# Seven block products for eight in five turns of a feed-forward, with weight sums made on VectorE

**Profiler page.** The page is one execution under the profiler, slowest core; times in us unless marked ns, Lnnn a source line. Parts: engine busy times, 40 slices in busy tenths (PEclk is TensorE's granted clock), DMA queues, the critical chain, the costliest instruction groups (busy, mean ns, idle before and its releaser), DMA issues.

```text
span 2631.7 us, 32816 instructions
## 1 busy us (share of the span) xinstructions
PE 2582.3 (98%) x12114; PEld 2075.9 (79%) x12114; DVE 1551.1 (59%) x1701; ACT 1164.9 (44%) x1524; POOL 55.1 (2%) x88
## 2 busy tenths in 40 slices
PE   7999989999999999999999999999999999999998
PEld 3667766788888888888888888888888888888887
DVE  2456654777775555558655454556555555656566
ACT  2344554443434444444544455444444444444444
POOL 1010110000000000000000000000000000000000
PEclk9999999999999999999999999999999999999999
DMA  9967776667776555555655545566565555555553
GB/s 391 392 238 289 278 258 226 254 222 249 248 244 218 192 191 191 189 189 181 219 183 191 176 158 171 186 204 239 181 203 186 187 188 191 191 190 186 187 187 128
DMA packets 263685, 563.85 MB, mean 214 GB/s; under 512 B 9314, under 2 KB 13588, under 8 KB 262444
## 3 DMA queue, kind: packets, MB, share of 16 engines
q1 hardware_dynamic: 261264, 549.25, 61.5%
q0 software_dynamic: 1952, 11.27, 1.2%
q10 hardware_dynamic: 380, 2.13, 0.2%
HBM read 558.40 MB, written 4.21 MB: 214 GB/s over the span
## 4 chain that ended last, share of the span: by engine, by line
PE 84%; DVE 2%; ACT 1%; issue 0%; POOL 0%; DVEq 0%; ACTq 0%; POOLq 0%
PE acc L481 78%; PE bank L564 2%; PE bank L513 1%; DVE w_lo L1791 1%; PE acc L801 0%; PE acc L714 0%; PE acc L766 0%; PE bank L723 0%; PE acc L712 0%; PE bank L576 0%; PE acc L956 0%; PE acc L957 0%; DVE x_res L2346 0%; DVE wide L2342 0%; ACT w_hi L1229 0%
## 5 line engine op out<-in xcount | busy, mean ns | idle before, releaser
L1791 DVE TENSOR_TENSOR w_lo<-raw,w_hi 128x1024 fp32r<-128x1024 f32 x852 | 1037.3, 1224 | 827.8 <-ACT w_hi L1229 797.9
L1229 ACT ACTIVATE w_hi<-raw 128x1024 fp32r<-128x1024 f32 x852 | 900.8, 1060 | 1047.8 <-PE acc L481 945.7
L481 PE MATMUL acc<-w_hi,actT_hi 128*128 128x512 f32 (+1 forms) x2112 | 832.0, 394 | 2.6 <-DVE actT_lo L1928 1.6
L481 PE MATMUL acc<-w_hi,actT_lo 128*128 128x512 f32 (+1 forms) x2112 | 820.2, 388 | 0.0
L481 PE MATMUL acc<-w_lo,actT_hi 128*128 128x512 f32 (+1 forms) x2112 | 819.7, 388 | 0.0
L481 PE MATMUL acc<-w_hi,mixT_hi 128*128 128x512 f32 (+1 forms) x1256 | 493.8, 393 | 2.4 <-DVE mixT_lo L1918 2.1
L481 PE MATMUL acc<-w_hi,mixT_lo 128*128 128x512 f32 (+1 forms) x1256 | 488.5, 389 | 0.0
L481 PE MATMUL acc<-w_lo,mixT_hi 128*128 128x512 f32 (+1 forms) x1256 | 487.8, 388 | 0.0
L481 PEld LDWEIGHTS acc<-w_hi,actT_hi 128*128 128x128 f32 x2112 | 396.6, 188 | 107.4 <-issue 19.2
L481 PEld LDWEIGHTS acc<-w_hi,actT_lo 128*128 128x128 f32 x2112 | 396.4, 188 | 82.5
L481 PEld LDWEIGHTS acc<-w_lo,actT_hi 128*128 128x128 f32 x2112 | 396.8, 188 | 79.3 <-issue 1.0
(11 more groups left out here) (291 smaller groups left out, 1123.0 us busy)
## 6 DMA issues: line engine op xcount, KB each, us to landing
raw<-in_w_ff SPq DMA_DIRECT2D x128, 1024.0 KB, 5.0
raw<-in_w_in SPq DMA_DIRECT2D x108, 1024.0 KB, 5.2
raw<-in_w_ada SPq DMA_DIRECT2D x64, 1024.0 KB, 6.3
raw<-in_w_gate SPq DMA_DIRECT2D x44, 1024.0 KB, 5.1
raw<-in_w_up SPq DMA_DIRECT2D x44, 1024.0 KB, 5.2
raw<-in_w_down SPq DMA_DIRECT2D x44, 1024.0 KB, 5.0
early_mix<-in_w_ada SPq DMA_DIRECT2D x16, 1024.0 KB, 10.2
wide<-in_w_ada SPq DMA_DIRECT2D x16, 1024.0 KB, 8.9
```

The source lines that it names most:

```text
L481: last_mm = pe.matmul(acc[p][:, t, 0:width], act[x][:, k0 + c, t * P:(t + 1) * P], w[:, u % SPL, c * NW:c * NW + width], start=first and c ...
L1229: act.activation(w_hi[:, u % SPL, :], raw[:, ld % RAW, (u % DU) * 1024:(u % DU + 1) * 1024], ACT.Copy) \
L1791: dve.tensor_tensor(w_lo[:, u % SPL, :], raw[:, ld % RAW, (u % DU) * 1024:(u % DU + 1) * 1024], w_hi[:, u % SPL, :].bitcast(F32), ALU.subt ...
```

**Timings so far.**

| what | before |
|---|---|
| time, median of 3 runs | 2634.26 us |
| span of the profiled execution | 2631.7 us |
| TensorE busy | 2582.3 us (98%) |
| VectorE busy | 1551.1 us (59%) |
| ScalarE busy | 1164.9 us (44%) |
| matmuls | 12114 |
| share of the chain that ended last on TensorE | 84% |

**Task.**

```python
h2 = rms_norm(x, g_norm2[l]) * (1 + sc2) + sh2
ffn = (jax.nn.silu(h2 @ w_gate[l]) * (h2 @ w_up[l])) @ w_down[l]   # w_gate, w_up 2048 x 5632, w_down 5632 x 2048
x = x + gt2 * ffn
```

**Change tried.** Five of the feed-forward's turns (blocks 5 to 9 of gate and up) are rewritten. Gate and up of one block are computed together, in four steps of four chunks of 128 rows. Two chunks of a step stay as they were (eight products of 128x128 by 512). The other two chunks, by two token tiles, times gate and up, are a 2x2 by 2x2 block product and take seven products in place of eight. Its factors need sums: those of the activations are made once ahead of the turns (`mix_pair`), those of the weights (T1 to T4, 128x512 each) by VectorE in each step, from the raw gate and up buffers, and they are split into high and low parts as the weights are. A step has six slots in the rings of four in place of four units: two products, two, two, one, four, four. The sums of the next step are made after the split of the fourth slot, those of the first step ahead of its first split. `raw` buffers are released at the sixth slot (gate) and after the fifth (up) of a step, and gate and up loads alternate. The seven sums are put together on VectorE and ScalarE at the end of gate and up, and the down projection uses two other accumulators than before. The first turns keep their form (three in a loop and one written out).

```diff
+S_TURNS = 5
+S_STEPS = 4
+S_LOAD = len(GAPS) + 8 + 4 * 12
+S_SLOT = DU * S_LOAD
+S_SLOTS = 6 * S_STEPS + 8
+
+
+def slot_of(u):
+
+    if S_SLOT <= u < S_SLOT + S_TURNS * S_SLOTS:
+        turn_, r = divmod(u - S_SLOT, S_SLOTS)
+        first = S_LOAD + 12 * turn_
+        if r < 6 * S_STEPS:
+            j, q = divmod(r, 6)
+            gate, up = first + 2 * j, first + 2 * j + 1
+            return (("pair", gate, 1, up), ("sums", 1), ("sums", 0), ("quarter", up, 3), ("half", up, 0),
+                    ("half", gate, 0))[q]
+        return ("half", first + 8 + (r - 6 * S_STEPS) // DU, (r - 6 * S_STEPS) % DU)
+    if u >= S_SLOT:
+        u -= S_TURNS * (S_SLOTS - 12 * DU)
+    return ("half", u // DU, u % DU)
+
+
+def split_by(w):
+
+    if S_LOAD <= w < S_LOAD + 12 * S_TURNS:
+        turn_, r = divmod(w - S_LOAD, 12)
+        at = S_SLOT + S_SLOTS * turn_
+        if r < 2 * S_STEPS:
+            return at + 6 * (r // 2) + (6, 5)[r % 2]
+        return at + 6 * S_STEPS + DU * (r - 2 * S_STEPS + 1)
+    return DU * (w + 1) + (S_TURNS * (S_SLOTS - 12 * DU) if w >= S_LOAD else 0)
...
+        tsum = sb("tsum", [P, 2, UC * NW])
+        tmp = tsum[:, 0, :].rearrange("p (a n) -> p a n", a=2)
+        probs = tsum[:, 1, :].rearrange("p (a s) -> p a s", a=4)
         att = sb("att", [P, 6 * S])
         attw = att[:, 0:2 * S].rearrange("p (t s) -> p t s", t=TT)
         attT = att[:, 2 * S:4 * S].rearrange("p (t s) -> p t s", t=TT)
         ostg = att[:, 4 * S:5 * S].rearrange("p (t d) -> p t d", t=TT)
         pst = att[:, 5 * S:6 * S].rearrange("p (t d) -> p t d", t=TT)
         cc = att[:, 0:4 * (S + 2)].rearrange("p (k s) -> p k s", k=4)
+        pairT = att[:, 0:2 * S].rearrange("p (c s) -> p c s", c=2)
+        mixed = att[:, 2 * S:4 * S].rearrange("p (n s) -> p n s", n=4)
...
+            def product(dst, x, u, c, first, last):
+
+                for s, (k, w) in enumerate(((0, w_hi), (0, w_lo), (1, w_hi))):
+                    ins = pe.matmul(dst, x[k], w[:, u % SPL, c * NW:(c + 1) * NW], start=first and s == 0,
+                                    stop=last and s == 2)
+                return ins
+
+            def next_slot():
+
+                u = L.n["unit"]
+                pe.wait_ge(lo_ready, L.next("unit"))
+                return u
+
+            def strassen(n_):
+
+                tok = lambda k, t: [a[:, k, t * P:(t + 1) * P] for a in ACTT]
+                for j in range(S_STEPS):
+                    k0, k1 = 4 * j + 2, 4 * j + 3
+                    x5, x7, x6, x3 = [[a[:, 8 + 2 * j + n // 2, (n % 2) * P:(n % 2 + 1) * P] for a in MIXT]
+                                      for n in range(4)]
+                    first, last = j == 0, j == S_STEPS - 1
+                    if first:
+                        acc_taken(2)
+                        acc_taken(0)
+                    u = next_slot()
+                    product(acc[2][:, 0, :], tok(k0, 0), u, 0, first, last)
+                    product(acc[0][:, 0, :], tok(k1, 0), u, 1, first, False).then_inc(unit_used, 1)
+                    u = next_slot()
+                    product(acc[2][:, 1, :], x6, u, 0, first, last)
+                    product(acc[0][:, 1, :], tok(k1, 1), u, 1, first, False).then_inc(unit_used, 1)
+                    if first:
+                        b7, _ = wait_bank()
+                        b5, _ = wait_bank()
+                    u = next_slot()
+                    ins = product(bank[b7][:, :], x7, u, 1, first, last)
+                    if last:
+                        ins.then_inc(bank_full[b7], 1)
+                    product(bank[b5][:, :], x5, u, 0, first, last).then_inc(unit_used, 1)
+                    if first:
+                        acc_taken(1)
+                    u = next_slot()
+                    for s, (k, w) in enumerate(((0, w_hi), (0, w_lo), (1, w_hi))):
+                        ins = pe.matmul(acc[1][:, 0, :], x3[k], w[:, u % SPL, 0:NW], start=first and s == 0, stop=False)
+                        if s == 0 and last:
+                            ins.then_inc(bank_full[b5], 1)
+                    ins.then_inc(unit_used, 1)
+                    for p in (1, 0):
+                        u = next_slot()
+                        for c in range(UC):
+                            for t in range(TT):
+                                ins = product(acc[p][:, t, :], tok(4 * j + c, t), u, c,
+                                              first and c == 0 and p == 1 and t == 1, last and c == 1)
+                        ins.then_inc(unit_used, 1)
...
-            loop(4, {**turn_, "bank": 4, "groups": 1, "load": 16}, ffn1)
-            loop(F1 // NW - 6, {**turn_, "bank": 2}, ffn1)
+            loop(3, {**turn_, "bank": 4, "groups": 1, "load": 16}, ffn1)
+            ffn1(None)
+            pe.wait_ge(mixed_ready, S_STEPS)
+
+            def ffn1s(i):
+                strassen(i)
+                down(None, accs=(2, 1))
+                pe.wait_ge(stg_ready, L.next("stg"))
+                turn_stage()
+            loop(S_TURNS - 1, {"unit": S_SLOTS, ("acc", 0): 1, ("acc", 1): 3, ("acc", 2): 3, "stg": 1, "bank": 4}, ffn1s)
+            ffn1s(None)
...
-                        sem_, m = lo_ready, DU * count
+                        sem_, m = lo_ready, split_by(count - 1)
...
+            for block_ in range(5, 5 + S_TURNS):
+                for r in range(0, D, 4 * P):
+                    for w in (A["w_gate"], A["w_up"]):
+                        load(w[r:r + 4 * P, block_ * NW:(block_ + 1) * NW].rearrange("(k p) n -> p k n", p=P))
+                down(A["w_down"], (block_ - 1) * NW)
...
-                ld = LOADS_W[u // DU]
-                act.wait_ge(raw_in[ld % RAW], L.landed(ld))
+                slot = slot_of(u)
+                if slot[0] == "sums":
+                    if slot[1] == 1:
+                        act.wait_ge(sums_ready, L.next("sums"))
+                else:
+                    ld = LOADS_W[slot[1]]
+                    act.wait_ge(raw_in[ld % RAW], L.landed(ld))
                 if u >= SPL:
 
                     act.wait_ge(unit_used, L.value("split", u - SPL + 1))
-                act.activation(w_hi[:, u % SPL, :], raw[:, ld % RAW, (u % DU) * 1024:(u % DU + 1) * 1024], ACT.Copy) \
-                    .then_inc(hi_ready, 1)
+                if slot[0] == "sums":
+                    act.activation(w_hi[:, u % SPL, :], tsum[:, slot[1], :], ACT.Copy).then_inc(hi_ready, 1)
+                elif slot[0] == "quarter":
+                    act.activation(w_hi[:, u % SPL, 0:NW], raw[:, ld % RAW, slot[2] * NW:(slot[2] + 1) * NW], ACT.Copy) \
+                        .then_inc(hi_ready, 1)
+                else:
+                    act.activation(w_hi[:, u % SPL, :], raw[:, ld % RAW, slot[2] * 1024:(slot[2] + 1) * 1024],
+                                   ACT.Copy).then_inc(hi_ready, 1)
...
+            def save_first():
+
+                act.wait_ge(stg_ready, L.value("stg", L.n["stg"]))
+                act.wait_ge(unit_used, L.value("unit", L.n["unit"] - 1))
+                act.activation(sq[:, 0:NW], acc[2][:, 0, :], ACT.Copy).then_inc(first_saved, 1)
+
+            def silu_sum():
+
+                act.wait_ge(gate_summed, L.next("gate"))
+                act.activation(sq, sq, ACT.Silu).then_inc(act_ready, 1)
+
+            def ffn1s(i):
+                skip_banks(2)
+                units(S_SLOTS, {6 * S_STEPS - 5: save_first, 6 * S_STEPS: silu_sum})
+                L.next("stg")
+                hidden_hi()
+            loop(S_TURNS - 1, {"unit": S_SLOTS, "split": S_SLOTS, "load": 12, "stg": 1, "bank_hi": 2, "bank": 4,
+                               "sums": S_STEPS, "gate": 1}, ffn1s)
+            ffn1s(None)
...
-                ld = LOADS_W[u // DU]
+                slot = slot_of(u)
+                n = UC * NW
+                if slot[0] == "pair" and (u - S_SLOT) % S_SLOTS == 0:
+                    dve.wait_ge(lo_ready, L.value("split", u - 3))
+                    sums(LOADS_W[slot[1]], LOADS_W[slot[3]])
+                if slot[0] == "sums":
+                    src = tsum[:, slot[1], :]
+                elif slot[0] == "quarter":
+                    n = NW
+                    src = raw[:, LOADS_W[slot[1]] % RAW, slot[2] * NW:(slot[2] + 1) * NW]
+                else:
+                    src = raw[:, LOADS_W[slot[1]] % RAW, slot[2] * 1024:(slot[2] + 1) * 1024]
                 dve.wait_ge(hi_ready, L.next("split"))
-                dve.tensor_tensor(w_lo[:, u % SPL, :], raw[:, ld % RAW, (u % DU) * 1024:(u % DU + 1) * 1024],
-                                  w_hi[:, u % SPL, :].bitcast(F32), ALU.subtract).then_inc(lo_ready, 1)
+                dve.tensor_tensor(w_lo[:, u % SPL, 0:n], src, w_hi[:, u % SPL, 0:n].bitcast(F32),
+                                  ALU.subtract).then_inc(lo_ready, 1)
+                if slot[0] == "quarter" and slot_of(u + 3)[0] == "pair":
+                    dve.wait_ge(lo_ready, L.value("split", u))
```

(138 more changed lines are left out.)

**Predicted.** The prediction took TensorE to bound the kernel. It put a turn at +4 us and five turns at +20 us, or +5 us if both loads land in time, and named 2651 us, range 2637 to 2662.

**After the run.** The edit cost 1.2% of the run time.

| what | before | after |
|---|---|---|
| time, median | 2634.13 us (2632.52 to 2635.91, 4 runs) | 2665.85 us (2661.73 to 2668.67, 4 runs) |
| ratio to before | | 1.0119, 95% interval 1.0106 to 1.0133 |
| span of the profiled execution | 2631.7 us | 2666.9 us |
| matmuls | 12114 | 12054 |

What follows compares the result with a forecast made beforehand.

Steps and rivals of the forecast that it cites:

- Seven products for eight give 13.6 us: TensorE, five turns of four steps: 3 of every 48 matmuls of a step go, 0.68 us per step, 13.6 us saved.
- TensorE stands 1 us in each of three steps, 1.7 us in the first, 3.7 us per turn from the order: Ahead of the fifth split: VectorE needs 5.7 us, TensorE has 4.8 us of work; 3.7 us lost against 2.7 us saved.
- (0.26, 0.60, 0.69, 2.8, 1.23): Microseconds up to the fifth split's end: lag, ACT, VectorE's half-size split, next step's sums, fifth split; given as 5.7 us.
- The second load lands late and costs 1.5 us more, twice per turn: Loads of steps three and four: second megabyte lands at 7.7 us, sums could start 6.2 us after issue.
- The way to the other side: VectorE gains unseen lead, sums hide, most of 13.6 us arrives: 2623 us; chance of faster by over 0.2%: 0.08.

**Why the prediction was right in its direction and wrong in its size.**

The forecast was 2651 us (2637 to 2662), slower than before; measured were 2665.85 us, above the range. Its own terms sum to 2654 us (20 us above before); why it named 2651 is not said.

**The main cause.** In each step VectorE makes the weight sums of the next step between the fourth and the fifth slot's split. With the sums moved behind the sixth split, and nothing else changed, the kernel took 2624.95 us in place of 2665.85 us, 0.33% faster than before (ratio 0.9967, 0.9955 to 0.9978): the place of the sums costs 40.9 us (39.9 us with each kernel set against the kernel before timed beside it). One slot later than in the change it took 2644.02 us. Of the 40.9 us, 18.4 us go when the sums no longer wait for a load and stay where they are; the other 22.5 us are the order, with some 3 us of lower clock behind its waits in them. The sums are 2.8 us of work in a place of the step where VectorE has no lead: the fourth slot's buffer comes free only when TensorE begins the step, and TensorE then has 4.8 us of work ahead of the fifth slot, while the fifth slot's low part, behind the sums, came 5.4 us into the step even when no load was waited for (4.8 us and the 0.6 us by which TensorE's next start was late).

**"Seven products for eight give 13.6 us": right.** With the sums last a turn takes 63.5 us and before 66.2 us, 2.7 us less in each of five turns; the whole kernel is then 8.2 us under before, near the 13.6 us less the 4.8 us of the preparation described below.

**"TensorE stands 1 us in each of three steps, 1.7 us in the first, 3.7 us per turn from the order": right in sum, not step by step.** With the sums read from buffers that had long landed, so that only the order is left, the kernel took 2647.42 us and TensorE lost 3.7 us in the turn read, but as 2.1 us in the first step and 0.75 us in each of the next two (what the start behind each wait loses is counted in). The forecast's own addends (0.26, 0.60, 0.69, 2.8, 1.23) make 5.6 us and not its 5.7 us, so 0.8 us and not 1 us; that the errors of the steps cancel is luck.

**"The second load lands late and costs 1.5 us more, twice per turn": right, in part by luck.** In the ten steps where that could happen the sums waited 14.9 us for it: 1.57 to 1.75 us in seven, 0.30 us in one, 2.96 us in one (its load took 8.5 us), nothing in one. In the seven the load landed some 7.3 us after its issue (7.7 forecast) and the sums could have begun 5.6 us after it (6.2 forecast); the two errors nearly cancel. Order and landing together were forecast at 6.7 us per turn; TensorE waited 35.0 us in five turns, 7.0 us each.

**What failed is the sum, which stopped at the waits: two terms were missing.** The first is the clock. The forecast put it at nothing, without a word, and it had been full in every turn before. In the changed kernel it fell to the lower level six times within the five turns, each time behind such a wait, and 44 matmuls followed each other at 0.43 us in place of 0.23 us: 8.7 us. With the sums last TensorE never waited in the turns and kept the full clock. That the waits bring the lower clock is read from the traces, and not every wait does. With the sums one slot later the clock stayed full through 14 waits, of which 13 set two starts 0.66 to 1.7 us apart and one 3.0 us. With the sums read from landed buffers it fell twice, each time behind starts 2.2 to 2.3 us apart. In the changed kernel the six falls stood behind distances of 2.25 to 3.98 us, and six others of 2.26 to 2.68 us brought none; what decides between those stays open.

The second is the preparation ahead of the turns: the sums of the activations. The forecast costed only the turns and said nothing of them. They put 4 times 3 us on VectorE while it splits and ends the first gate and up block; TensorE waited 4.68 us for the hidden block's product in place of 1.31 us, and the stretch up to the next turn's product ended 4.8 us later: 3.4 us of waiting and 1.3 us of the lower clock behind it. Without this preparation the kernel took 2659.61 us, 6.2 us less (5.5 us with each set against the kernel before timed beside it); what is left between these figures and 4.8 us is within the spread of the runs (2661.73 to 2668.67 us).

With both terms added to the forecast's 20 us, 20 and 8.7 and 4.8 make 33.5 us, beside 31.7 us between the medians and 35.2 us between the two traces.

**The way to the other side** ("VectorE gains lead that isn't seen, the sums hide, 2623 us") is what the kernel does with the sums at another place (2624.95 us), not at the one of the change. VectorE's lead is bounded by the ring, not by its speed: idle for 13 to 14 us of each turn, it could use none of that at the fourth slot.

**What to carry to other kernels.**

An engine whose total fits (here VectorE's 57.8 us in a turn of 70.9 us) can still stop the one that sets the pace, if extra work stands at the point where a ring lets it have no lead; write out, slot by slot, when a buffer comes free and when its successor is needed, and put the work behind the last slot with the longest cover. Making something sooner isn't making it earlier for the engine that waits: it pushes what stands behind it, and it moves the need for a load nearer to its issue. And where a forecast finds waits on TensorE, price the lower clock that may stand behind them (here 8.7 us on 35.0 us of waiting, none on 18 us of mostly shorter waits), and price the one-off preparation too.

**What the hardware showed that was not expected.**

- TensorE's granted clock fell to the 1.2 GHz level again and again inside a stretch in which the engine was at most briefly idle. The distance between starts went from 0.227 us to 0.427 us. It happened behind six of the fifteen waits of the five turns, with distances between starts of 2.71, 2.25, 2.64, 2.59, 2.30 and 3.98 us, and not behind others of 2.63, 2.53, 2.28, 2.55, 2.26 and 2.68 us: the length of the wait alone doesn't decide. In the kernel with the sums one slot later, where the distances were at most 1.7 us but for one of 3.0 us, the clock stayed full throughout its turns. The Trainium skill's page "TensorE: Matmul & The Clock Gate" (Part 1, "Wait — 56ns, not 53.3ns?") gives 426.7 ns from start to start for 512 columns at the lower clock and 215.7 ns at the full one; the trace agrees on the first (0.427 us) and is 0.011 us higher on the second (0.227 us).
- Two 1 MB loads issued 0.4 us apart: the second landed 7.1 to 7.4 us after its issue (once 8.5 us), against a median of 5.0 us for the loads before, so it paid some 2.1 to 2.4 us more behind the one ahead.
